# First projection: the order in which ScalarE rounds weight quarters and row columns

### What is the reference?

```python
def hybrid_mixer(h, w_in, ...):            # h = rms_norm(x, norm_mix_g), 512 x 1024
    proj = h @ w_in
    dq, dk, dv, mq, mk, mv, mo, mi, mf = jnp.split(proj, ...)   # dq, dk, dv: 512 columns each
    ...
```

### Which lines change?

ScalarE did slices 0 to 3 of the dq weights, then column blocks 0 to 3 of the rows, and from then on slices and columns in turn. After the change it does slice 0, column blocks 0 to 3, then slice 1, column 4, slice 2, column 5, slice 3, column 6, slice 4, column 7, slices 5, 6 and 7. The instructions are the same in number and size, and nothing changes on the other engines.

```diff
-            for k in range(4):
-                high_dq(k)
+            high_dq(0)
             act.wait_ge(sem("first_loaded"), 16)
             for k in range(KD):
                 o = filled(U["x_t", k])
                 act.activation(r32(hT[:, k, :]), o[:, :], ACT.Copy, scale=g_mix[:, k:k + 1])\
                    .then_inc(sem("high_ready"), 1)
-                if k >= 3 and k < 7:
-                    high_dq(k + 1)
+                if k >= 3:
+                    high_dq(k - 2)
+            for k in (6, 7):
+                high_dq(k)
             high_parts("dk")
```

### What did one profiled run look like?

How to read it: one execution, slowest core, us unless ns; L and a number is a source line. 1 busy time by engine, 2 the same in 40 slices (tenths; PEclk the granted TensorE clock), 3 DMA queues, 4 the chain that set the end, 5 groups by cost and what they waited for, 6 DMA issues and landing times. The chain is left out here.

```text
span 1456.8 us, 16850 instructions
## 1 busy us (share of the span) xinstructions
PE 1321.5 (91%) x6352; PEld 887.1 (61%) x6352; DVE 544.8 (37%) x1062; ACT 426.0 (29%) x835; POOL 388.6 (27%) x368
## 2 busy tenths in 40 slices
PE   7999999999999899978777777868999998999899
PEld 6777778888768533322222322327888887887566
DVE  3679855540333411111111111137311325464662
ACT  5343364643412000000000000025222224344641
POOL 7653222746411112211211111100535530000320
PEclk9999999999999999999999999979999999999999
DMA  7441221443406999999999999972323222221100
GB/s 240 121 141 59 74 101 58 174 145 116 173 5 245 372 420 419 423 419 422 424 421 423 424 422 421 423 298 79 116 91 112 87 87 87 88 87 58 58 22 37
DMA packets 74797, 305.62 MB, mean 210 GB/s; under 512 B 10540, under 2 KB 10716, under 8 KB 53608
## 3 DMA queue, kind: packets, MB, share of 16 engines
q1 hardware_dynamic: 68088, 293.23, 51.9%
q0 software_dynamic: 6640, 11.45, 2.5%
HBM read 295.20 MB, written 14.68 MB: 213 GB/s over the span
## 5 line engine op out<-in xcount | busy, mean ns | idle before, releaser
L795 POOL TENSOR_TENSOR ring_rounded<-ring,ring_rounded 128x512 fp32r<-128x512 f32 x192 | 253.4, 1356 | 336.8 <-ACT ring_rounded L1570 336.8
L916 PE MATMUL bank<-HT_rounded,ring_rounded 128*128 128x512 f32 (+1 forms) x576 | 220.3, 382 | 4.9 <-DVE ring_rounded L2546 2.3
L917 PE MATMUL bank<-ring_rounded 128*128 128x512 f32 (+1 forms) x576 | 217.9, 378 | 0.0
L918 PE MATMUL bank<-HT_rounded,ring_rounded 128*128 128x512 f32 (+1 forms) x576 | 217.9, 378 | 0.0
L1265 PE MATMUL bank<-ring,B 128*64 128x512 f32 x704 | 162.3, 607 | 30.3 <-DMA ring<-in_w 29.5
L918 PE MATMUL bank<-ring_rounded 128*128 128x512 f32 x352 | 138.2, 392 | 0.0
L1570 ACT ACTIVATE ring_rounded<-ring 128x2048 fp32r<-128x2048 f32 x54 | 102.8, 1914 | 108.5 <-DMA ring<-in_w_in_a 46.7
L2428 DVE TENSOR_TENSOR B<-bank,small 128x512 f32<-128x512 f32 x32 | 22.1, 692 | 287.6 <-PE bank L1255 287.6
L916 PEld LDWEIGHTS bank<-HT_rounded,ring_rounded 128*128 128x128 f32 x576 | 108.8, 189 | 30.9 <-issue 4.6
L1265 PEld LDWEIGHTS bank<-ring,B 128*64 128x64 f32 x704 | 49.9, 139 | 126.0 <-issue 88.1
L918 PEld LDWEIGHTS bank<-HT_rounded,ring_rounded 128*128 128x128 f32 x576 | 108.8, 189 | 20.1
(11 more groups left out here) (404 smaller groups left out, 1991.6 us busy)
## 6 DMA issues: line engine op xcount, KB each, us to landing
ring<-in_w SPq DMA_DIRECT2D x88, 1024.0 KB, 30.6
A<-in_w SPq DMA_DIRECT2D x20, 2048.0 KB, 32.9
ring<-in_w SPq DMA_DIRECT2D x11, 2048.0 KB, 33.1
HT<-in_w SPq DMA_DIRECT2D x20, 1024.0 KB, 31.8
XN<-in_w SPq DMA_DIRECT2D x20, 1024.0 KB, 30.2
ring<-in_w_in_a SPq DMA_DIRECT2D x16, 1024.0 KB, 5.1
ring<-in_w_in SPq DMA_DIRECT2D x14, 1024.0 KB, 7.4
ring<-in_w_in_b SPq DMA_DIRECT2D x8, 1024.0 KB, 5.5
```

Of the source, the lines that this page charges most:

```text
L795: last = pool.tensor_tensor(r32(lo), lo, r32_read(quarter(g, True)[:, k, :]), ALU.subtract)
L916: pe.matmul(o, r32(a_hi), r32(b_hi), start=first, stop=False)
L917: pe.matmul(o, r32(a_hi), r32(b_lo), start=False, stop=False)
L918: return pe.matmul(o, r32(a_lo), r32(b_hi), start=False, stop=last)
```

### How long did it take before?

| | before |
|---|---|
| time, median of 3 (lowest to highest) | 1455.26 us (1453.73 to 1459.21) |
| profiled execution: time, span | 1458.65 us, 1456.8 us |
| mean granted TensorE clock | 0.983 |
| TensorE matmul busy (PE) | 1321.5 us, 91% |
| VectorE busy (DVE) | 544.8 us, 37% |
| ScalarE busy (ACT) | 426.0 us, 29% |
| GpSimd busy (POOL) | 388.6 us, 27% |
| span from 60 to 80 us: PE busy | 20.00 of 20.00 us |

### What happened to the run time?

Change in run time: +0.25%.

The changed kernel takes 1460.43 us (median of 15 runs, 1456.07 to 1465.62); the kernel before took 1456.75 us (1452.10 to 1461.55) in 15 runs beside it. The ratio is 1.0025, with a 95% interval of 1.0013 to 1.0036: slower by 1.9 to 5.2 us, most likely 3.7.

The account below looks back on a forecast made before the run. The prediction took the start to be bound by TensorE's wait for ScalarE's first column, then by GpSimd's low halves before dk. GpSimd's 1.6 us delay added to 1455.26 us gave 1456.9 us, range 1452.8 to 1460.5 us.

Parts of the forecast that it names:

- TensorE starts about 1.6 us earlier: Kernel start, dq product: the first column moves ahead of three slices of 0.55 us, so TensorE starts near 14.5 us.
- the weight side: Start of dq: low half 1 of the weights is there by about 17.2 us, just ahead of TensorE's use.
- GpSimd, starved by the late slice 1, does dq's low halves 1.6 us later: Before dk: slice 1 is rounded only at 15.84 us, so GpSimd ends dq's low halves near 24.65 us, not 23.05.
- the small loads and dk's low halves follow without slack: GpSimd after dq's low halves: the delay passes on, so dk starts near 47.7 us instead of 46.12.
- The early start turns into a wait of about 4.9 us: TensorE before dk: its 1.6 us earlier start only lengthens the wait, to about 4.9 us from 1.7.
- The lateness travels on to the end: After dk: TensorE is fully busy from 60 to 80 us and the ring's refill waits for dk, so lateness carries on.
- The sum, plus 1.6 us: Whole kernel: 1455.26 + 1.6 = 1456.9 us, a tenth of a per cent slower.
- The strongest way to the other side: Behind dk: VectorE's gate chain and dq rotation, 1.6 us earlier, set the attention's start; time near 1453.7 us; no separate chance.
- 1456.9 us: Whole kernel: the predicted time, range 1452.8 to 1460.5 us, with 95% chance of staying within 0.5%.

### Why was the prediction right, and one size was off?

The main cause of the slowdown of 3.7 us (ratio 1.0025, 1.0013 to 1.0036) is that TensorE's second product, dk, waits on GpSimd, and the change makes GpSimd 1.6 us later: dk's first matmul moved from 46.12 to 47.71 us. TensorE also idled longer ahead of it, 5.06 us instead of 1.72, and then ran its first twelve passes at about half the pace, so that the attention started at 93.90 us instead of 89.86. With both undone (three small loads issued in GpSimd's new gap, TensorE multiplying the identity in its wait) and the changed order kept, the kernel took 1456.58 us against 1456.5, ratio 1.0005 (0.9991 to 1.0018). That lateness at this place reaches the end is shown, on a larger one of 6.3 us; that the 2.4 us of the slow passes do is shown only up to the attention.

- *TensorE starts about 1.6 us earlier.* Right: 14.38 us against 16.15, 1.77 us earlier, of which 0.22 us is that ScalarE's first slice came that much sooner in that execution. As forecast, the weight side kept up: from there to dk TensorE has no wait in the profile.
- *GpSimd, starved by the late slice 1, does dq's low halves 1.6 us later; the small loads and dk's low halves follow without slack.* Right: it idled 1.56 us, the small loads began at 24.61 us instead of 22.99, dk's first matmul came 1.59 us later. With three loads moved into that gap dk started at 46.22 us, within 0.1 us of its old place.
- *The early start turns into a wait of about 4.9 us.* Right: 5.06 us. Time gained ahead of an engine that another one holds up is only waited out.
- *The lateness travels on to the end.* Right: with dk made 6.30 us late in the kernel before, by extra copies on GpSimd, and TensorE kept busy so that its clock stayed up, the time grew by 6.6 us (4.1 to 9.2).
- *The sum, plus 1.6 us.* Right in sign, too small: the measured change is 1.9 to 5.2 us. The term that was mis-sized is the price of the longer wait: it was counted as idle time alone, already in dk's late start, with all passes behind it at the old pace. At a granted clock of 0.51 instead of 1.00, the first twelve took 0.43 us each instead of 0.23, 2.41 us more by the time of the thirteenth. That the idle did it is shown: with the wait filled by unused multiplications the passes were at 0.23 us at once and the attention started at 91.84 us instead of 93.90. It happens with the lateness undone too: there TensorE, begun early, still idled 3.48 us, and the attention was 2.6 us late. The time of that kernel, a ratio of 1.0017 (1.0003 to 1.0030), agrees with a loss from the early start alone.
- *The strongest way to the other side, GpSimd's delay finding slack behind dk so that the time ends near 1453.7 us*, didn't come. VectorE's gate chain began at 43.27 us instead of 44.53, after a wait that the profile puts down to the last of the late small loads, but its third step ended at 48.2 us instead of 47.1. And in the profiled executions of the two kernels and of five variants of them the attention started 43.7 to 43.8 us after dk where dk's first passes were fast, and 45.5 to 46.3 us where they were slow.
- *1456.9 us.* Measured 1460.43 us, 3.5 us more. Of these, 1.5 us is the kernel before, whose median was 1455.26 us over three runs and 1456.75 over fifteen; the rest, 2.0 us, is what the change cost beyond the forecast 1.6 us. That the time is still inside the stated range, whose upper end is 1460.5 us, by 0.07 us, is luck.

What stays open is how much of those 2.4 us at the attention's start reaches the end. The traces show them up to there, and 1.6 + 2.4 = 4.0 us fits the measured 3.7 us; but 1.6 us alone lies only just below the measured interval. Three pairs of kernels differ only in whether TensorE's idle is filled with unused multiplications, and the ratio differs by less than was due: 1.0025 idle and 1.0023 filled for the changed kernel; 1.0017 and 1.0005 for the one with three loads in GpSimd's gap; 1.0048 and 1.0045 for the kernel before with dk made 6 us late. That is 0.0002, 0.0012 and 0.0003 where 0.0012 to 0.0017 was due, each ratio with an interval of 0.0010 to 0.0018 to either side. The slow stretch itself is in the timed runs too: their mean granted clock was 0.9825 idle and 0.9848 filled, 0.9838 and 0.9857, 0.9823 and 0.9828. So the three pairs lean to only a part of the 2.4 us reaching the end, and none of them decides it.

One reason why single executions can't decide it is that the clock falls at other places in some of them, and those of one kernel spread over 5 to 10 us. Around 215 us the profiled kernel before lost 3.3 us to it and the changed one nothing, after the same idle of 2.07 us. Of 27 runs of the kernel before, the three with a mean granted clock of 0.980 or less took 1458.6 to 1460.3 us, the five with 0.987 or more 1453.1 to 1457.3 us.

### What carries over to other kernels?

Before an engine is started earlier, look for the next place where it waits for another one, and follow that engine back in program order: work that feeds two consumers in turn must stay fed, and a gap in it goes through to everything behind it. A wait of TensorE can have two prices, the wait and the clock behind it; a start that is earlier by 1.6 us and only makes the next wait longer may end in a loss. Where the effect is a few tenths of a per cent, read it between two points of the trace (here dk's start and the attention's) and check in longer, exaggerated versions that it is carried to the end.

### What did the runs show of the hardware?

- After idles of 3.48, 5.06 and 7.83 us the granted clock of TensorE was at its lower level for the next 12, 11 and 8 passes (0.43 us each) and part of one more; after 1.72 us it was not. After 2.07 us, at another place, it fell in one execution (0.66 as the mean from 215 to 225 us) and not in another (1.00); after 2.35 us, in the attention, it fell in the one execution that waited so long there (0.53 from 101 to 108 us). The Trainium skill ("TensorE: Matmul & The Clock Gate", section "What's actually happening") also calls the number of slow matmuls variable from run to run.
- Two small VectorE instructions of the gate chain (4 x 512) took 0.42 and 0.68 us in the kernel before, where GpSimd had just finished, and 1.73 and 1.74 us after, where they ran while GpSimd still subtracted (1.25 us an instruction). The Trainium skill ("SBUF — State Buffer", section "Who interferes with whom") says that a VectorE instruction in a two-port mode contends with GpSimd for a shared pair of ports, and that whoever issues first holds the pair for its whole instruction while the other is blocked. These durations fit that; whether these instructions are of that kind isn't shown, and no run tested it.
